# Recurrence gates in two unsplit fp32 products a head, a thirteenth general slot, and the second weight slab split by halves

### What is the reference?

```python
def rg_lru(x, w_r, b_r, w_i, b_i, lam):          # x: the recurrent branch after the causal convolution
    xb = x.reshape(B, S, LRU_BLOCKS, LRU_BLOCK_DIM)                     # 8 heads of 128 channels, S = 512
    r = sigmoid(einsum('bsnd,nde->bsne', xb, w_r).reshape(B, S, W) + b_r)
    i = sigmoid(einsum('bsnd,nde->bsne', xb, w_i).reshape(B, S, W) + b_i)
    log_a = -LRU_C * r * softplus(-lam)
    a = exp(log_a); u = sqrt(-expm1(2.0 * log_a)) * (i * x)
    return associative_scan(h_t = a_t h_(t-1) + u_t)

def reference(...):
    proj = einsum('bsd,de->bse', rms_norm(x, norm_g), w_in)             # D_MODEL 2048 to 10240 columns
    q, k, v, g_attn, xr, g_lru, m_attn, m_lru = split(proj)
    ya = moba_attention(rms_norm(q), rms_norm(k), v) * silu(g_attn)
    yb = rg_lru(causal_depthwise_conv(xr), ...) * silu(g_lru)
    merged = sigmoid(m_attn) * (ya @ w_up_attn) + sigmoid(m_lru) * (yb @ w_up_lru)
    x = x + merged @ w_out
    return x + (p @ w_ple) * sigmoid(rms_norm(x) @ w_ple_gate + b_ple_gate)
```

### What was edited?

The splits of the gates' weights (ScalarE and GpSimd) and of the convolution's result (ScalarE and VectorE) are dropped, with their buffers and semaphores. The six fp32r products a head become two fp32 products on `w_gates` and `xc`. `lru_stages`, the working memory of the recurrence, shrinks from 6 slabs and a quarter to 5 slabs, and `stage` grows from 12 slabs to 13: a slot that is open from the start in place of one that opens after the recurrence. In the play that orders the work, gates are held back 4.0 us (2.5 before) and the column sums `rstd` 3.0 us (2.0). The refill of a gates buffer waits for the gates' products. The second unit slab is split in two halves on ScalarE and VectorE, and its first two pieces wait for the first half alone.

```diff
@@ -72,9 +72,9 @@
 LAST_FILL = 3
 LOOK = 8
 FIRST_US, LAND_US, TURN_US = 0.5, 4.0, 0.14
-PE_LATE = {"rstd": 2.0, "gates": 2.5, "scores": 2.5, "probs_turn": 2.5, "q_turn": 1.5, "gl_turn": 1.5}
+PE_LATE = {"rstd": 3.0, "gates": 4.0, "scores": 2.5, "probs_turn": 2.5, "q_turn": 1.5, "gl_turn": 1.5}
 SPLIT_US = 4.0
-STAGES = 12
+STAGES = 13
 WARM = 10
@@ -146,7 +146,7 @@
 ROWS_PLACE = RING[-1]
 SECOND_PLACE, THIRD_PLACE = (place for place in range(SPLITS) if place != ROWS_PLACE)
 AREAS = [("stage", STAGES), ("early_ml", 1), ("early_ma", 1), ("early_ple", 1), ("early_y", 1), ("early_q", 1), ("mid", 2), ("squares", 1), ("squares_b", 1),
-         ("norm_a", 1), ("norm_b", 1), ("lru_rows", 1), ("lru_parts", 3), ("lru", 2), ("heads", 1), ("late", 8), ("merged", 1), ("x1g", 1), ("own", 1), ("soft", 2),
+         ("norm_a", 1), ("norm_b", 1), ("lru_rows", 1), ("lru_parts", 1), ("lru", 3), ("heads", 1), ("late", 8), ("merged", 1), ("x1g", 1), ("own", 1), ("soft", 2),
          ("rows", 2), ("probs", 4), ("second", 2), ("third", 2), ("keys", 1), ("tok", 1),
@@ -213,17 +213,11 @@
         step("act", "root", 0, 2.4, [("pe", "rstd", 0)])
         step("dve", "root", 0, 3.6, [("act", "root", 0)])
         for n, u in enumerate(XR_ORDER):
-            step("act", "wg", n, 0.4, [("pe", "gates", n - 1) if n else gates_in], 3.0)
-            step("pool", "wg", n, 0.9, [("act", "wg", n)] + ([("pool", "softplus", 0)] if n == 0 else []), 3.0)
             step("dve", "xr_take", n, 0.7, [("pe", "slab", ("unit", max(u, FIRST - 1), 1)), ("dve", "root", 0),
                                             ("dve", "conv", n - 2) if n >= 2 else None,
                                             ("dve", "xr_take", n - 1) if n else None])
-            step("dve", "conv", n, 3.3, [("dve", "xr_take", n)] + ([("dve", "xc_split", n - 1), ("pool", "xc_used", n - 1)] if n
-                                                               else []))
-            step("act", "xc_split", n, 0.63, [("dve", "conv", n)])
-            step("dve", "xc_split", n, 0.7, [("act", "xc_split", n)])
-            step("pe", "gates", n, 1.45, [("pool", "wg", n), ("dve", "xc_split", n), ("act", "i_gate", n - 1) if n
-                                          else ("act", "root", 0)])
+            step("dve", "conv", n, 3.3, [("dve", "xr_take", n)] + ([("pool", "xc_used", n - 1)] if n else []))
+            step("pe", "gates", n, 1.75, [gates_in, ("dve", "conv", n), ("act", "i_gate", n - 1) if n else ("act", "root", 0)])
             step("act", "i_gate", n, 2.75, [("pe", "gates", n)] + ([("pool", "scan", n - 1)] if n else []))
             step("act", "decay", n, 2.75, [("act", "i_gate", n)] + ([("pool", "softplus", 0)] if n == 0 else []))
             step("pool", "xc_used", n, 1.4, [("act", "i_gate", n)])
@@ -454,7 +448,7 @@
                     pick = min(ready, key=lambda k: (self.due_of(k, ready_at(k)), k[1]))
                 us = self.us[pick]
                 if e == "pe":
-                    wide = pick[1] == "gates" or pick[1] == "piece" and pick[2][0][0] in ("unit", "rows")
+                    wide = pick[1] == "piece" and pick[2][0][0] in ("unit", "rows")
                     us += TURN_US if wide != was_wide else 0.0
                     was_wide = wide
                 start[pick], end[pick] = t, t + us
@@ -536,7 +530,7 @@
 SLOTS = sorted(set(SLOT))
 LOADED = [16 * SLOT[:load + 1].count(SLOT[load]) for load in range(len(LOADS))]
 FIRST_IN = {area: min(i for i in range(len(LOADS)) if SLOT[i][0] == area) for area in {a for a, _ in SLOTS}}
-GATES_AT = [next(i for i, what in enumerate(STEPS.loads) if STEPS.start["dma", "load", what] > STEPS.end["pool", "wg", n] + 4.0)
+GATES_AT = [next(i for i, what in enumerate(STEPS.loads) if STEPS.start["dma", "load", what] > STEPS.end["pe", "gates", n] + 4.0)
@@ -600,15 +594,11 @@
         with ExitStack() as area:
             xr_pad = area.enter_context(nc.sbuf_tensor("xr_pad", [P, 2, 4 + SEQ], F32))
             xc = area.enter_context(nc.sbuf_tensor("xc", [P, SEQ], F32))
-            parts = area.enter_context(nc.sbuf_tensor("parts", [P, 2, SEQ], F32R))
             w_gates = area.enter_context(nc.sbuf_tensor("w_gates", [P, 2, 2 * P], F32))
-            wg_hi = area.enter_context(nc.sbuf_tensor("wg_hi", [P, 2 * P], F32R))
-            wg_lo = area.enter_context(nc.sbuf_tensor("wg_lo", [P, 2 * P], F32R))
             valid = area.enter_context(nc.sbuf_tensor("valid", [P, SEQ], F32))
             scratch = area.enter_context(nc.sbuf_tensor("scratch", [P, 4, SEQ], F32))
-        lru_stages = sb("lru_stages", [P, 6 * SLAB + 2 * P])
+        lru_stages = sb("lru_stages", [P, 5 * SLAB])
         r_s, i_s, a_s, m_s = (scratch[:, i, :] for i in range(4))
-        xc_hi, xc_lo = parts[:, 0, :], parts[:, 1, :]
 
 
@@ -849,7 +838,7 @@
                     sy.dma_start(p_raw[:, :, :], pT_own).then_inc(p_loaded, 16)
                 for g in range(HEADS - 2):
                     if i == GATES_AT[g]:
-                        sy.wait_ge(wg_split, g + 1)
+                        sy.wait_ge(gates_done, g + 1)
                         sy.dma_start(w_gates[:, g % 2, :], w_gates_in[g + 2]).then_inc(gates_loaded[g % 2], 16)
                 if i == BIAS_AT:
@@ -917,10 +906,6 @@
                         pool.tensor_scalar(den, z, 2.0, None, ALU.add).then_inc(lam_den, 1)
                     if name == "softplus":
                         softplus_and_mask()
-                    if name == "wg":
-                        pool.wait_ge(wg_hi_ready, n + 1)
-                        pool.tensor_tensor(wg_lo[:, :], w_gates[:, n % 2, :], wg_hi[:, :].bitcast(F32), ALU.subtract)\
-                            .then_inc(wg_split, 1)
                     if name == "xc_used":
                         pool.wait_ge(i_ready, n + 1)
@@ -1023,7 +1008,9 @@
                         if w == 0 and j == 0:
                             first_products()
                             continue
-                        if j == (PAIR if w == 0 else 0):
+                        if SPLIT_NO[w] == 1 and j == 0:
+                            pe.wait_ge(w_first_split, 2)
+                        elif j == (PAIR if SPLIT_NO[w] < 2 else 0):
                             wait_split(pe, w)
                     elif what != "rows":
@@ -1080,17 +1067,15 @@
                         pe.matmul(kb_i[:, :], ones[:, :], even, start=True, stop=False)
                         pe.matmul(kb_i[:, :], ones[:, :], odd, start=False, stop=True).then_inc(ss_ready, 1)
                     if name == "gates":
-                        pe.wait_ge(wg_split, n + 1)
-                        pe.wait_ge(xc_split, n + 1)
+                        pe.wait_ge(gates_loaded[n % 2], 16 * (n // 2 + 1))
+                        pe.wait_ge(conv_done, CONV * (n + 1))
                         if n >= 1:
                             pe.wait_ge(i_ready, n)
                         else:
                             pe.wait_ge(rms_ready, 1)
                         for i, dst in enumerate((pk_r, kb_i)):
                             part = slice(i * P, (i + 1) * P)
-                            pe.matmul(dst[:, :], wg_hi[:, part], xc_hi, start=True, stop=False)
-                            pe.matmul(dst[:, :], wg_hi[:, part], xc_lo, start=False, stop=False)
-                            mm = pe.matmul(dst[:, :], wg_lo[:, part], xc_hi, start=False, stop=True)
+                            mm = pe.matmul(dst[:, :], w_gates[:, n % 2, part], xc[:, :], start=True, stop=True)
                         mm.then_inc(gates_done, 1)
                     if name == "q_turn":
@@ -1155,7 +1140,12 @@
                 wait_loaded(sc, w)
                 if at >= SPLITS:
                     sc.wait_ge(slab_used, SPLIT_SLABS[at - SPLITS] + 1)
-                sc.copy(w_hi[:, RING[at], :], slot(LOAD_OF["w", w])).then_inc(w_hi_ready, 1)
+                if at == 1:
+                    for c in range(2):
+                        half = slice(c * SEQ, (c + 1) * SEQ)
+                        sc.copy(w_hi[:, RING[at], half], slot(LOAD_OF["w", w])[:, half]).then_inc(w_hi_ready if c else w_first_hi, 1)
+                else:
+                    sc.copy(w_hi[:, RING[at], :], slot(LOAD_OF["w", w])).then_inc(w_hi_ready, 1)
 
             def split_row_hi(i, c):
@@ -1247,14 +1237,6 @@
                     if name == "q_root":
                         sc.wait_ge(q_summed, 1)
                         sc.activation(q_scale[:, :], q_ss[:, :], ACT.Sqrt, scale=1.0 / P, bias=eps[:, :]).then_inc(q_rooted, 1)
-                    if name == "wg":
-                        sc.wait_ge(gates_loaded[n % 2], 16 * (n // 2 + 1))
-                        if n >= 1:
-                            sc.wait_ge(gates_done, n)
-                        sc.copy(wg_hi[:, :], w_gates[:, n % 2, :]).then_inc(wg_hi_ready, 1)
-                    if name == "xc_split":
-                        sc.wait_ge(conv_done, CONV * (n + 1))
-                        sc.copy(xc_hi, xc[:, :]).then_inc(xc_hi_ready, 1)
```

(22 more changed lines are left out.)

### Where does the old version spend its time?

How to read it: one execution, slowest core, us unless ns; L and a number is a source line. 1 busy time by engine, 2 the same in 40 slices (tenths; PEclk the granted TensorE clock), 3 DMA queues, 4 the chain that set the end, 5 groups by cost and what they waited for, 6 DMA issues and landing times.

```text
span 476.1 us, 6825 instructions; the slowest of 8 cores (472.8 to 476.1 us)
## 1 busy us (share of the span) xinstructions
PE 458.8 (96%) x2257; PEld 274.6 (58%) x2257; DVE 188.0 (39%) x228; ACT 182.5 (38%) x239; POOL 55.5 (12%) x81
## 2 busy tenths in 40 slices
PE   7999999999999899999999999999999999999984
PEld 6785467383737364655637488536888853333320
DVE  3857637645964753451216121662121111011022
ACT  4953246747657577232232211462234210101010
POOL 1067002232233122000000000020000000000000
PEclk9999999999999999999999999999999999999999
DMA  8999999999999749999999999799999999999992
GB/s 232 331 284 340 339 321 311 343 328 320 327 337 327 267 133 262 335 337 342 307 340 339 303 335 338 263 284 335 337 347 302 338 297 319 339 345 303 342 341 88
DMA packets 41680, 147.11 MB, mean 309 GB/s; under 512 B 4640, under 2 KB 6064, under 8 KB 41648
## 3 DMA queue, kind: packets, MB, share of 16 engines
q1 hardware_dynamic: 41648, 146.69, 94.4%
HBM read 146.15 MB, written 0.52 MB: 308 GB/s over the span
## 4 chain that ended last, share of the span: by engine, by line
PE 63%; DMA 12%; SPq 7%; DVE 7%; issue 4%; ACT 4%; POOL 2%; DVEq 0%; ACTq 0%; POOLq 0%
PE bank L970 25%; PE bank L947 7%; PE bank L949 7%; PE bank L948 7%; SPq L844 6%; DMA stage<-w_slabs 4%; DMA probs_stages<-w_slabs 4%; DMA w_gates<-w_gates_in 4%; PE bank L983 3%; PE bank L996 3%; PE bank L984 3%; PE bank L985 3%; DVE xc L1415 1%; DVE xc L1411 1%; PE bank L1011 1%
## 5 line engine op out<-in xcount | busy, mean ns | idle before, releaser
L947 PE MATMUL bank<-act,w_hl 128*128 128x512 f32 x254 | 100.7, 396 | 2.1 <-DVE w_hl L1331 1.6
L949 PE MATMUL bank<-act,w_hl 128*128 128x512 f32 x254 | 99.0, 390 | 0.0
L948 PE MATMUL bank<-act,w_hl 128*128 128x512 f32 x254 | 99.0, 390 | 0.0
L947 PEld LDWEIGHTS bank<-act,w_hl 128*128 128x128 f32 x254 | 47.6, 188 | 22.7 <-issue 13.3
L970 PE MATMUL bank<-stage,x_own 128*64 128x512 f32 x260 | 60.3, 596 | 0.0
L949 PEld LDWEIGHTS bank<-act,w_hl 128*128 128x128 f32 x254 | 47.7, 188 | 10.2
L948 PEld LDWEIGHTS bank<-act,w_hl 128*128 128x128 f32 x254 | 47.7, 188 | 9.4
L970 PEld LDWEIGHTS bank<-stage,x_own 128*64 128x64 f32 x260 | 17.9, 137 | 34.8 <-issue 34.8
L1331 DVE TENSOR_TENSOR w_hl<-stage,w_hl 128x1024 fp32r<-128x1024 f32 x18 | 22.2, 1233 | 23.8 <-ACT w_hl L1158 23.7
L1158 ACT CAST w_hl<-stage 128x1024 fp32r<-128x1024 f32 x18 | 18.6, 1040 | 22.8 <-DMA stage<-w_slabs 12.6
L983 PE MATMUL bank<-probsT_hi,w_hl 128*128 128x512 f32 x64 | 25.4, 396 | 0.0
(11 more groups left out here) (276 smaller groups left out, 629.1 us busy)
## 6 DMA issues: line engine op xcount, KB each, us to landing
stage<-w_slabs SPq DMA_DIRECT2D x117, 512.0 KB, 16.2
lru_stages<-w_slabs SPq DMA_DIRECT2D x29, 512.0 KB, 13.3
late_stages<-w_slabs SPq DMA_DIRECT2D x21, 512.0 KB, 19.0
early_stages<-w_slabs SPq DMA_DIRECT2D x20, 512.0 KB, 17.1
soft_stages<-w_slabs SPq DMA_DIRECT2D x14, 512.0 KB, 18.6
ring_stages<-w_slabs SPq DMA_DIRECT2D x13, 512.0 KB, 18.6
probs_stages<-w_slabs SPq DMA_DIRECT2D x8, 512.0 KB, 14.0
row_stages<-w_slabs SPq DMA_DIRECT2D x7, 512.0 KB, 18.9
```

The source lines that it names most:

```text
L947: pe.matmul(dst, hi, act[:, k, 0, :], start=k == 0, stop=False)
L948: pe.matmul(dst, hi, act[:, k, 1, :], start=False, stop=False)
L949: return pe.matmul(dst, lo, act[:, k, 0, :], start=False, stop=k == KC - 1)
```

### How long did it take before?

| | us |
|---|---|
| median of 3 runs (lowest to highest) | 477.94 (476.47 to 495.5) |
| time of the profiled execution | 477.62 |
| its span on the slowest core (all cores) | 476.1 (472.8 to 476.1) |
| TensorE busy, share of the span | 458.8, 96% |
| VectorE busy / ScalarE busy / GpSimd busy | 188.0 / 182.5 / 55.5 |
| read from HBM, mean rate | 146.15 MB, 308 GB/s |

### What happened to the run time?

Change in run time: +0.53%.

The changed kernel takes 479.57 us (median of 7 runs, 478.58 to 480.18) against 477.16 us beside it. The ratio is 1.0053, with a 95% interval of 1.0039 to 1.0067: about 2.5 us slower, where some 1.4 us faster was forecast. Over its seven runs the mean span of a core is 475.4 us and that of the slowest core 477.9 us; over 23 runs of the kernel before, in the first group of the experiments, they are 472.6 and 474.7 us.

A forecast was written before the change was run, and what follows sets the result against it. TensorE was taken to bound the kernel until the last twenty microseconds, where the DMA queue is as late. TensorE's +3.0 - 3.3 - 0.8 = -1.1 us and DMA's at most 1.6 us gave 477.6 to some 476.2 us, range 473.3 to 479.5.

The forecast's parts named there:

- one more general slot lets one more slab land ahead of that hole: DMA queue, 160 to 185 us: one slab, 1/280 of the traffic, lands earlier, at most 1.6 us gained at the queue's end.
- The waits of the gates: TensorE's three waits for the last split of the convolution's result: nearly all of 3.3 us expected back.
- The products' own time: Gates on TensorE: two unsplit products take about 1.9 us against 1.45 us for six split ones; +3.0 us in the sum.
- The second slab by halves: TensorE's longest wait for a split: splitting the second slab by halves takes it away, -0.8 us.

### Why was the prediction wrong?

**The main cause.** The step of the change that cost most is the thirteenth slot, the one that was to gain. With it alone undone in the changed kernel, a core takes 1.6 us less; the kernel before takes 1.9 us less in the same group of runs (standard error about 0.35 us for each). On cores with a mean clock above 0.990 these are 472.3 and 471.9 against 473.9 us, on cores at 0.98 to 0.990 475.7 and 475.3 against 477.2 us. With a third buffer for the gates' weights added to both, undoing the slot took 1.2 us off the mean core (0.3) and moved the ratio to the kernel before from 1.0042 to 1.0025. In the result itself the whole loss was 2.8 us on the mean core (475.4 against 472.6 us), so the slot is between two fifths and four fifths of it. The second cost is TensorE's own work, 1.3 us longer with the unsplit gates.

**The step that failed** is "one more general slot lets one more slab land ahead of that hole", at most 1.6 us that "arrives at the end of the queue". The hole is the stretch from 160 to 185 us in which the queue of loads ran below its capacity. With the change it got shallower (the mean of the cores went from 0.63 to 0.78 of capacity), but the stretch ahead of it fell from 0.96 to 0.81, and from 135 to 185 us together 12.9 MB moved where 13.0 had. Compared with and without the slot, both with three weight buffers, the slot put the queue 0.3 MB ahead at 160 us, and 0.7 MB behind at 460 us, about 2 us at 330 GB/s; TensorE waited 0.8 us a core for the last slabs instead of 0.2. So nothing arrived at the end. The slot is not an added one. It takes the place of one that opens after the recurrence, and with it the play sent 125 of the 259 slab loads to another area. Loads are issued in one fixed order, each waiting for its own slot on the issuing engine, so one slot that frees late holds up all behind it. The Trainium skill says in "DMA: Bandwidth & Descriptors", section "Anatomy of one DMA — SWDGE (gpsimd) path", that a DMA's semaphore wait happens on the issuing sequencer and not on the DMA engines. This case's traces agree: in the changed kernel the issuing SyncE waited 64.4 us in 18 places for the split that frees a slab's slot.

How the exchange of slots costs its 1.2 to 1.6 us is not shown. The two executions compared are 2.2 us apart in the mean of the cores, and 1.0 us of that is there before the first product of the attention's rows, as idle time of TensorE up to 185 us (7.9 against 6.6 us). The 0.7 MB at 460 us stands against 1.6 to 2.3 MB between the cores of one execution. Whether the queue's lag holds TensorE up, or TensorE's lag frees the slots later, these traces do not tell, nor which loads' slots are the bad ones.

**The waits of the gates.** Forecast was that nearly all of 3.3 us comes back with the splits gone. The waits for the split did vanish on every core. But two things were overlooked in the diff. The splits had also freed the weight buffer early; without them the first refill was issued at 77 us instead of 54, and every core waited 1.7 to 2.8 us for it. And on five of eight cores TensorE had half clock right behind that wait, so that gates that take 1.9 us at that place took 2.5 to 3.5 us. The Trainium skill, "TensorE: Matmul & The Clock Gate", section "HAM oscillation — how this bites in real kernels", describes such a case: behind a wait for a DMA the clock is low and the next products run slow. The trace agrees on five cores and not on the other three. From 60 to 185 us TensorE's idle time fell by only 1.1 us a core, from 3.3 to 2.2, and in the two profiled executions half clock cost as much again, so of the forecast -3.3 us about nothing came. Over all runs the mean clock of a core is 0.9972 before and 0.9953 after, worth some 0.9 us by an estimate (0.0019 x 475 us); but with the third buffer it is 0.9951, so it doesn't hang on this wait alone. Taking the wait away with a third buffer gave 1.0 us on the mean core (ratio 1.0053 to 1.0042, intervals overlapping). With an earlier refill the mean core gained as much, 475.4 to 474.2 us, and the ratio nothing (1.0052); 0.7 to 2.8 us came back at 130 us, where TensorE turns q and waits for its scaling on VectorE. With twelve slots the wait stayed at 1.0 to 2.1 us and the time was that of before. It was a real wait, and a minor cause.

**The products' own time.** Forecast +3.0 us, from a sum of the unsplit products' price. Among fp32r products a head's gates went from 1.38 to 1.72 us (six starts 0.23 us apart, then four 0.43 us apart), and between fp32 products of the own tokens from 1.58 to 1.91 us; 8 x 0.34 is 2.7 us. From the start to the first product of the attention's rows, less idle time and half clock, TensorE's work grew by 1.3 us, from 317.4 to 318.7. Where the gates and the column sums were held back no longer than before (2.5 and 2.0 us), the stretch from the column sums to that product holds the same products as in the kernel before. There the work grew by 2.0 us, from 279.0 to 281.0. So the term was too large by 1.0 to 1.7 us; where the rest of the 2.7 us went is not shown. Part of the error is the price itself: 0.96 us a product was read off the first column sum, whose first half takes 0.1 us more behind a product of another kind; in a row a product takes 0.86 us. The products alone don't explain the loss, but they are a lasting cost: with unsplit gates, three weight buffers, that old placing and twelve slots the kernel is still some 1.5 us longer than before.

**The second slab by halves.** Forecast -0.8 us. The wait at 15 us that it was aimed at is gone on every core: 0.4 to 1.5 us on six of eight cores before, and back with 0.5 to 1.2 us on all but one when the slab is split whole. TensorE's idle time in the first 24 us went from 4.7 to 3.9 us a core. But the other kernels with the halves have 3.6 to 4.3 us there and the one without them 4.2, so this is not told from the spread. From 24 to 60 us it rose by 1.2 us, from 0.9 to 2.1, with a wait for the first rows of the recurrence (0.6 to 1.7 us on seven cores), behind the column sums that are now held back longer, and a wait at 38 us for the split of a weight slab (up to 2.3 us). With unsplit gates as the only other change, the halves made no difference that could be told (473.6 and 473.2 us on cores above 0.990, 476.5 and 476.6 on the others).

**What stays open.** The steps aren't additive. With three weight buffers and thirteen slots, the old placing of the gates and column sums took 0.7 us off; with twelve slots, the kernel with the old placing stood about 1 us higher than the one with the later placing (473.6 against 472.3 us and 476.5 against 475.7, where the number of weight buffers differs too). Each step reorders TensorE's whole list and the slot of many loads, and what one arrangement gains another loses. Nothing tried with unsplit gates beat the kernel before: the best ratio was 1.0025, and with the slot alone undone the mean core was 0.3 us above it, less than the standard error. That no arrangement can beat it is not shown.

### What carries over to other kernels?

When an operation is dropped, ask what its end released: here a split was also what freed a buffer for a transfer that took up to 20 us. A slot that opens early in exchange for one that opens late is no added slot; read the bytes moved by several points in time, not only in the hole that it is meant to fill. Where transfers and products are both near their limits, as here, an idle stretch taken out of one place can reappear at the next dependence, so sum up the idle time of all stretches and cores before booking a gain. Before comparing the work in a stretch of two traces, count that the same products stand in it; before comparing cores by a mean clock, see when they lost it.

### What did the runs show of the hardware?

- Behind one and the same wait for the gates' weights five cores (2.1 to 2.8 us of idle time) had a stretch of half clock and three (1.7 to 2.0 us) kept full clock. The length of the wait doesn't decide it alone: with three buffers a core kept full clock behind 2.7 idle us at 129 us, and in the kernel with the slot alone undone one of two cores with 2.1 us of idle time did. The five cores ended at 475.5 to 478.7 us and the three at 472.1 to 473.2 us.
- An unsplit fp32 product of 128x128 by 512 takes 0.86 us in a row of such, and an fp32r product 0.23 us (start to start).
